# HGRN stage of a hybrid decoder layer: leaf products on VectorE, one sum per head placed by a block mask, level products of two heads in a row

**Profile.** One profiled execution on the slowest core, in us unless ns is written; L12 is line 12 of the kernel. 1 busy time (PEld: TensorE's weight loads), 2 busy tenths in 40 slices (PEclk: granted clock), 3 DMA queues, 4 the chain that ended last, 5 costly groups with the idle time before them and its releaser, 6 DMA issues. The chain is left out here.

```text
span 1626.0 us, 29384 instructions
## 1 busy us (share of the span) xinstructions
PE 1518.9 (93%) x11204; PEld 1210.3 (74%) x11204; DVE 960.7 (59%) x2575; ACT 796.9 (49%) x1112; POOL 497.1 (31%) x636
## 2 busy tenths in 40 slices
PE   6999999999899999999999879999999968999998
PEld 5788888877777777777777656767777746777776
DVE  4323221126676777677667668888888866544432
ACT  4424333235656456555645456666666644432320
POOL 2333323333356645654665500000000002212220
PEclk9999999999999999999999969999999988999999
DMA  8543344446111011110101142000000019865642
GB/s 296 211 156 127 114 148 155 156 181 202 71 54 39 34 40 60 33 41 34 59 34 41 50 160 97 27 27 27 14 27 14 14 60 307 267 214 180 222 155 70
DMA packets 82973, 171.50 MB, mean 105 GB/s; under 512 B 9234, under 2 KB 20242, under 8 KB 82834
## 3 DMA queue, kind: packets, MB, share of 16 engines
q1 hardware_dynamic: 82834, 169.62, 30.5%
HBM read 112.97 MB, written 56.62 MB: 104 GB/s over the span
## 5 line engine op out<-in xcount | busy, mean ns | idle before, releaser
L92 PE MATMUL h_banks<-h_w_hi,h_x_hi 128*128 128x512 f32 x1088 | 435.2, 400 | 20.5 <-DVE h_x_lo L669 13.0
L93 PE MATMUL h_banks<-h_w_lo,h_x_hi 128*128 128x512 f32 x1088 | 425.6, 391 | 0.0
L94 PE MATMUL h_banks<-h_w_hi,h_x_lo 128*128 128x512 f32 x1088 | 425.4, 391 | 0.0
L92 PEld LDWEIGHTS h_banks<-h_w_hi,h_x_hi 128*128 128x128 f32 x1088 | 205.4, 189 | 63.5 <-DVE h_x_lo L669 13.4
L94 PEld LDWEIGHTS h_banks<-h_w_hi,h_x_lo 128*128 128x128 f32 x1088 | 205.1, 189 | 43.8
L93 PEld LDWEIGHTS h_banks<-h_w_lo,h_x_hi 128*128 128x128 f32 x1088 | 205.6, 189 | 39.2
L145 POOL TENSOR_TENSOR h_stage_or_levels<-h_stage_or_levels,h_qk_or_hgrn 128x128 f32<-128x128 f32 x192 | 107.0, 557 | 228.8 <-ACT h_stage_or_levels L605 228.8
L1121 ACT ACTIVATE p_scores<-p_scores,p_nmx 128x256 f32<-128x256 f32 (+15 forms) x128 | 153.1, 1196 | 6.2 <-DVE p_nmx L1172 6.0
L1257 PE MATMUL p_ops<-p_V,p_WT 128*128 128x128 f32 x1088 | 147.7, 281 | 8.7 <-ACT p_WT L1130 8.3
L679 DVE TENSOR_REDUCE h_ss<-h_xs_sq_or_tok 128x8 f32<-128x512 f32 x34 | 21.7, 680 | 210.1 <-ACT h_xs_sq_or_tok L501 210.1
L1257 PEld LDWEIGHTS p_ops<-p_V,p_WT 128*128 128x128 f32 x1088 | 133.5, 194 | 15.8 <-ACT p_WT L1130 14.5
(11 more groups left out here) (220 smaller groups left out, 2688.7 us busy)
## 6 DMA issues: line engine op xcount, KB each, us to landing
h_stage_or_levels<-in_w_in SPq DMA_DIRECT2D x32, 512.0 KB, 6.5
h_xs_sq_or_tok<-in_xT SPq DMA_DIRECT2D x17, 512.0 KB, 5.9
h_qk_or_hgrn<-in_x SPq DMA_DIRECT2D x17, 512.0 KB, 5.9
tmp_xh_s<-h_x_hi SPq DMA_DIRECT2D x17, 512.0 KB, 3.6
tmp_xl_s<-h_x_lo SPq DMA_DIRECT2D x17, 512.0 KB, 4.7
h_x_hi<-tmp_xh_s SPq DMA_DIRECT2D x17, 512.0 KB, 3.7
h_x_lo<-tmp_xl_s SPq DMA_DIRECT2D x17, 512.0 KB, 4.6
f_xt<-in_x SPq DMA_DIRECT2D x16, 512.0 KB, 4.8
```

Of the source, the lines that this page charges most:

```text
L92: eng.matmul(out, x_hi[:, k, :], w_hi[:, k, :], start=(k == 0), stop=False)
L93: eng.matmul(out, x_hi[:, k, :], w_lo[:, k, :], start=False, stop=False)
L94: mm = eng.matmul(out, x_lo[:, k, :], w_hi[:, k, :], start=False, stop=(k == KD - 1))
```

**Old kernel.**

| | before |
|---|---|
| median of 3 runs | 1629.45 us (1625.3 to 1636.62) |
| span of the profiled execution | 1626.0 us |
| TensorE matmul busy (PE) | 1518.9 us, 93% |
| VectorE busy (DVE) | 960.7 us, 59% |
| ScalarE busy (ACT) | 796.9 us, 49% |
| GpSimd busy (POOL) | 497.1 us, 31% |
| 500 to 550 us of the span | PE 46.39, DVE 39.90, ACT 27.02, POOL 23.69 us busy, TensorE clock 1.00 |
| 700 to 750 us of the span | PE 48.30, DVE 35.70, ACT 30.38, POOL 28.14 us busy, TensorE clock 1.00 |

**Reference program.**

```python
hq = jax.nn.silu(hq)
f = lb + (1.0 - lb) * jax.nn.sigmoid(hf)
logf, hk = jnp.log(f), 1.0 - f
def step(S, inp):                       # one chunk of tokens
    qc, kc, lfc, vc = inp
    b = jnp.cumsum(lfc, axis=1)
    diff = b[:, :, None] - b[:, None, :]
    decay = jnp.exp(jnp.where(tri, diff, -jnp.inf))
    att = jnp.einsum('bthd,bshd,btshd->bhts', qc, kc, decay)
    o = jnp.einsum('bhts,bshv->bthv', att, vc) + jnp.einsum('bthd,bhdv->bthv', qc * jnp.exp(b), S)
    bC = b[:, -1]
    S_new = jnp.exp(bC)[..., None] * S + jnp.einsum('bshd,bshv->bhdv', kc * jnp.exp(bC[:, None] - b), vc)
    return S_new, o
```

**Patch.** The two leaf products of each half (queries with two slots, keys with two slots) move from GpSimd to VectorE, which does them after its differences, ahead of the output norm and the state update. A head's near levels are summed in one instruction over all 128 partitions; a multiply by a constant block mask puts the 32 columns of each strip into their place in a 128x128 block, and an add brings in the far levels and writes the attention block. TensorE's order is changed: the level products of heads 0 and 1 stand in a row, and so do those of heads 2 and 3, with quarters of the projections between them and the products that use the attention blocks. One more constant (64 KB) is loaded.

```diff
@@ decay_products, leaf_products
         pool.tensor_tensor(e_up, e_up, q_up, ALU.mult)
-        pool.tensor_tensor(e_lo, e_lo, k_lo, ALU.mult)
+        last = pool.tensor_tensor(e_lo, e_lo, k_lo, ALU.mult)
+    return last
+
+
+def leaf_products(dve, lv, q, k):
+
     n = q.shape[1]
-    pool.tensor_tensor(lv[:, LEAF_Q - n0:LEAF_QE + 1 - n0, :], lv[:, LEAF_Q - n0:LEAF_QE + 1 - n0, :],
-                       q[:, None, :].broadcast_to([P, 2, n]), ALU.mult)
-    return pool.tensor_tensor(lv[:, LEAF_K - n0:LEAF_KD + 1 - n0, :], lv[:, LEAF_K - n0:LEAF_KD + 1 - n0, :],
-                              k[:, None, :].broadcast_to([P, 2, n]), ALU.mult)
+    dve.tensor_tensor(lv[:, LEAF_Q:LEAF_QE + 1, :], lv[:, LEAF_Q:LEAF_QE + 1, :], q[:, None, :].broadcast_to([P, 2, n]), ALU.mult)
+    return dve.tensor_tensor(lv[:, LEAF_K:LEAF_KD + 1, :], lv[:, LEAF_K:LEAF_KD + 1, :], k[:, None, :].broadcast_to([P, 2, n]), ALU.mult)
...
+            sp.dma_start(place_mask[:, :, :], io["near_place"]).then_inc(s["mask_load"], 16)
...
             def q_columns(i):
                 act.wait_ge(s["qT_ps"], i + 1)
                 after(act, s["operands"], 2 * i)
+                after(act, s["leaf"], 2 * i)
...
@@ keep_pairs (VectorE)
                 dve.tensor_tensor(masked, near[h % 2], mask[:, :, :], ALU.mult).then_inc(s["masked"], 1)
+                dve.wait_ge(s["masked"], n + 1)
+                dve.tensor_reduce(near_sum, masked.rearrange("p l t -> p t l"), AX.X, ALU.add).then_inc(s["near_sum"], 1)
+                dve.wait_ge(s["near_sum"], n + 1)
+                dve.tensor_tensor(placed, near_sum[:, None, :].broadcast_to([P, P // BLK, BLK]), place_mask[:, :, :],
+                                  ALU.mult).then_inc(s["placed"], 1)
                 if n >= 2:
                     dve.wait_ge(s["av"], n - 1)
-                dve.tensor_copy(att[:, h % 2], far[h % 2]).then_inc(s["far"], 1)
-                dve.wait_ge(s["masked"], n + 1)
-                dve.wait_ge(s["far"], n + 1)
-                for j in range(0, P, BLK):
-                    last = dve.tensor_reduce(att[j:j + BLK, h % 2, j:j + BLK], masked[j:j + BLK].rearrange("p l t -> p t l"), AX.X, ALU.add)
-                last.then_inc(s["att"], 1)
+                dve.wait_ge(s["placed"], n + 1)
+                dve.tensor_tensor(att[:, h % 2], placed.rearrange("p j t -> p (j t)"), far[h % 2], ALU.add).then_inc(s["att"], 1)
...
+            def leaves(i):
+                for hf in range(2):
+                    dve.wait_ge(s["decay"], 2 * i + hf + 1)
+                    dve.wait_ge(s["qT"], i + 1)
+                    leaf_products(dve, lv[hf], half(qT, hf), half(kT, hf)).then_inc(s["leaf"], 1)
...
             differences(0, None)
+            leaves(0)
...
@@ step (VectorE)
                 if more:
                     cumulate(i)
                     differences(i, t)
+                    leaves(i)
                 o_norm(t)
                 carry(t, pt)
...
@@ levels, key_rows (TensorE)
                 pe.wait_ge(s["operands"], 2 * t + h // 2 + 1)
-                after(pe, s["far"], 4 * t + h - 1)
-                after(pe, s["masked"], 4 * t + h - 1)
+                pe.wait_ge(s["leaf"], 2 * t + h // 2 + 1)
+                after(pe, s["att"], 4 * t + h - 1)
...
-                pe.wait_ge(s["operands"], 2 * t + 2)
+                pe.wait_ge(s["leaf"], 2 * t + 2)
...
@@ step (TensorE)
                 group(i, p, 0)
                 group(i, p, 1)
                 levels(t, 0)
-                group(i, p, 3, (0,))
                 levels(t, 1)
+                group(i, p, 3, (0, 1))
                 out_rows(t, pt, 0)
                 head_columns(i, t)
-                group(i, p, 3, (1,))
+                group(i, p, 3, (2,))
+                out_rows(t, pt, 1)
                 levels(t, 2)
+                levels(t, 3)
                 key_rows(t)
-                out_rows(t, pt, 1)
-                group(i, p, 3, (2,))
-                levels(t, 3)
-                out_rows(t, pt, 2)
                 group(i, p, 3, (3,))
                 group(i, p, 2, (0,))
+                out_rows(t, pt, 2)
+                group(i, p, 2, (1,))
                 out_rows(t, pt, 3)
-                group(i, p, 2, (1,))
+                group(i, p, 2, (2,))
                 gains(t, pt)
-                group(i, p, 2, (2, 3))
+                group(i, p, 2, (3,))
```

More of the change, by code:

```diff
@@ L205, in pass_projections @@
         masked = late[:, 2048:2048 + NEAR * BLK].rearrange("p (l t) -> p l t", l=NEAR)
+        near_sum = late[:, 2048 + NEAR * BLK:2048 + (NEAR + 1) * BLK]
+        placed = late[:, 2560:2560 + P].rearrange("p (j t) -> p j t", t=BLK)
         att = late[:, 3072:3328].rearrange("p (b t) -> p b t", b=2)
@@ L211, in pass_projections @@
         mask = sb("mask", [P, NEAR, BLK])
+        place_mask = sb("place_mask", [P, P // BLK, BLK])
         wg = sb("wg", [P, KD])
@@ L229, in pass_projections @@
         s = {n: sem(n) for n in (
-            "consts", "ident", "eps", "lam_load", "lam", "lb_load", "lb", "lb_exp", "mask_load", "far",
+            "consts", "ident", "eps", "lam_load", "lam", "lb_load", "lb", "lb_exp", "mask_load", "near_sum", "placed", "leaf",
             "x_scaled", "x_hi", "x_lo", "x_tok", "x_ss", "x_root", "x_rs", "w_hi", "w_lo",
@@ L831, in step @@
                     differences(i, t)
+                    leaves(i)
                 o_norm(t)
                 carry(t, pt)
-            dve.wait_ge(s["mask_load"], 16)
+            dve.wait_ge(s["mask_load"], 32)
             for t in range(NP):
@@ L2022, in shape_constants @@
     near = np.stack([level[b:b + BLK, FAR:, b:b + BLK] for b in range(0, P, BLK)]).reshape(P, NEAR, BLK)
+    place = np.repeat(t[:, None] // BLK == np.arange(P // BLK)[None], BLK, axis=1).astype(np.float32).reshape(P, P // BLK, BLK)
     causal = np.zeros((P, 4 * P), np.float32)
@@ L2027, in shape_constants @@
     return {
-        "rope": rotary_table(), "level_mask": level, "near_mask": near, "causal": causal, "new_mask": new_mask, "is_map": is_map,
+        "rope": rotary_table(), "level_mask": level, "near_mask": near, "near_place": place, "causal": causal, "new_mask": new_mask, "is_map": is_map,
         "run_go": np.tile((t % DEC_T != 0).astype(np.float32)[None], (P, 1)),
```

**Forecast.** TensorE was taken to bound the HGRN stage; removing its waits, 16 x 1.78 = 28 us, less 3 us for a leftover wait and an extra mask load, gave 1629 - 25 = 1604 us, range 1593 to 1621.

**Outcome.** Change in run time: -0.84%.

| | after |
|---|---|
| median | 1616.13 us (1608.82 to 1619.98, 6 runs), beside 1628.6 us before (6 runs) |
| ratio to before | 0.9916, 95% interval 0.9894 to 0.9937 |
| span of the profiled execution | 1606.7 us |
| VectorE, GpSimd busy | 977.0 us, 453.7 us |

The kernel became 0.84% faster, about 13 us. That is within the range that was predicted, and half of the 25 us that were expected.

The account below looks back on a forecast made before the run.

Parts of the forecast that it names:

- What bounds the stage: HGRN stage: TensorE bounds the 32.0 us step, waiting 1.78 us a step for VectorE's sums and GpSimd's last leaf product.
- The price of the placing product: VectorE's chain per head: placing 0.28 us and adding 0.28 us, within 1.3 us, some 1.5 with hand-overs.
- the chain is hidden by the new order: TensorE's order: at least a quarter projection group lies between a pair of level products and the product that needs them.
- What the change could save: TensorE's two waits in the HGRN stage should go nearly whole: 16 x 1.78 = 28 us, less 3 us.
- The fold: VectorE's near-level sums: one sum over all partitions replaces four, saving 0.8 us a head, 3.2 us a step.
- The leaf products: Four a step move to VectorE at 0.69 us each, 2.8 us; GpSimd loses 5.2 us and ends before TensorE asks.
- The strongest way to the other side: Leaf products make VectorE's loop the bound: a step gains 1.0 us, kernel 1645 us; slower by over 1% had chance 0.05.

**Why the prediction was half right.**

**Main cause.** The change took out both waits of TensorE, and put in one new one. The placing product, which multiplies the sum of a head's near levels by the block mask, reads both operands from SBUF at a time when GpSimd is in a row of products of its own. In many steps it is then kept out until GpSimd pauses: 3.79 us in place of 0.29. That delays the first head's attention block, and TensorE waits 1.36 us for it. A step in which this happens (a held step; 12 of 16 in one profile, 5 of 16 in a second) takes 31.11 us, one in which it does not (a free step) 29.46 us, and one of the kernel before 31.88 us. With the sum in PSUM, so that the product reads one operand from each memory, all 64 placing products take 0.29 us and the kernel takes 1593.06 us instead of 1616.13: 23 of the 36 us that the idea was worth (1628.6 - 1593.06) were lost to this one operand. With the leaf products back on GpSimd, which lengthens its row, the same product was held for 6.6 us, again until GpSimd paused.

That the measured time lies in the predicted range is in part luck: the hold was in no term of the sum, and what it cost was made up in part by a gain without it that was larger than forecast, 36 us and not 25.

**What bounds the stage: right.** It was said that TensorE sets the time of a step and waits 1.78 us a step for VectorE's sums and GpSimd's last leaf product. With the sum in PSUM TensorE is busy for all of 441.9 us in 15 steps.

**The price of the placing product: the step that failed.** Placing and adding were taken as 0.28 us each, the mean of a copy from PSUM of the same size. That was right for the add (0.29 us) and not for the placing product. The placing product reads two SBUF operands and the copy reads none, and in the kernel before no instruction between a head's level products and its attention block did: the mask product read PSUM and SBUF, the copy PSUM, the sums one operand. The mean became 1.04 us, by 3.79 us in the first head of some steps. From there the sentence that the chain is hidden by the new order was wrong: two quarters of the projections, some 2.9 us, stand between the second head's level products and the first head's attention-times-value product, and 3.5 us more in VectorE's chain do not fit.

The Trainium skill, page "SBUF — State Buffer", section "Who interferes with whom", says that a VectorE instruction with two SBUF inputs contends with a GpSimd instruction that reads SBUF. The trace agrees: 3.79 us against 0.29 with one operand in PSUM. The same page of the Trainium skill, in its section "Summary: rules for kernel authors", says that the second of the two to issue blocks until the first finishes. Here a held placing product waited for more than one: after the one that started at 617.26 us six further GpSimd instructions started, and it ended only when GpSimd had to wait for its own result.

**What the change could save: too low.** TensorE's waits, 16 x 1.78 = 28 us, were the bound given. A free step saves 31.88 - 29.46 = 2.42 us, or 39 us in 16 steps. With the sum in PSUM and the old order of TensorE a step took 29.92 us; the new order gives 0.46 us on top, in busy time and not in waits. What in the order makes TensorE's work shorter was not taken apart, and 2.42 - 1.78 - 0.46 = 0.18 us a step are accounted for by neither.

**The fold: needless.** One sum over all partitions, placed by the mask, in place of four sums was to save 0.8 us a head. With a head's near levels summed strip by strip as before, in four sums, and the rest of the change kept, the kernel took 1593.73 us and TensorE's waits from 500 to 900 us were 0.4 us in all. So the old chain, which the prediction put at about 2.3 us, is hidden without the fold, once the leaf products are on VectorE and TensorE has its new order; there the fold brings the hold and nothing that can be seen. With TensorE's old order the fold was not undone, so what it is worth there is not shown.

**The leaf products: right.** Moving them to VectorE was to take GpSimd's last product off TensorE's path, at 0.69 us each on VectorE. They took 0.81 us on average, and TensorE did not wait for them. The move also shortens the row of GpSimd products that holds the placing product: with the leaf products back on GpSimd the hold was 6.6 us and the kernel took 1695.82 us, a part of it through a lower granted clock (last section). What the move is worth without the hold was not measured.

**The strongest way to the other side: not seen.** It was that VectorE's loop becomes the bound through the leaf products. With the sum in PSUM VectorE is busy for 324.87 of 441.9 us and TensorE never waits for it.

**What stays open.** Of two placing products that begin at the same place in GpSimd's row, 0.24 us into a product, one goes through in 0.36 us and one is held for 3.79 us. Two profiles of the changed kernel had 12 and 5 held steps of 16, with 1608.8 and 1599.3 us. What decides it shows in no row. Nor is every VectorE instruction with two SBUF operands held through GpSimd's row. The leaf products have two as well, and those of the second half run one by one in turn with GpSimd's products; each takes somewhat longer (0.94 us where the first half's take 0.69, and 0.91 us on GpSimd where 0.46 is usual), and none waits for the end of the row:

```profile
607.31 0.69 DVE L153 TENSOR_TENSOR h_stage_or_levels<-h_stage_or_levels,h_qk_or_hgrn 128x512 f32<-128x512 f32 x1
...
609.81 0.94 DVE L153 TENSOR_TENSOR h_stage_or_levels<-h_stage_or_levels,h_qk_or_hgrn 128x512 f32<-128x512 f32 x1 [1.21 <-ACT h_stage_or_levels L613]
...
610.16 0.91 POOL L145 TENSOR_TENSOR h_stage_or_levels<-h_stage_or_levels,h_qk_or_hgrn 128x128 f32<-128x128 f32 x1
```

No kernel had the leaf products moved alone, with the old order and without the fold. So how much of the gain is theirs, and how much needs the fold or the order beside them, stays open.

**What to carry to other kernels.**

Before pricing a new VectorE instruction by one of the same size, look at where its operands lie and what GpSimd does at that moment; an operand in PSUM can be worth more than a shorter chain. A duration of many times the median in one line (3,797 ns against 292, with a mean of 1,042) was here a wait inside the instruction, which VectorE's own idle time does not show, so ask for least, median and most. And undo a change part by part: here the part that cost the gain was the one that the order of TensorE and the moved leaf products had already made needless.

**What the hardware showed that was not expected.**

GpSimd seems to be kept out in the same way: its first product of a step takes 2.7 us in the changed kernel, and most others in the row take 0.46 us. VectorE's last differences and its first two leaf products run one after another at that time (606.1 to 608.6 us). No run tests this alone, and TensorE did not wait for it.

TensorE's granted clock fell in the kernel with the longest waits. With the leaf products on GpSimd TensorE waited 4.1 us in every step, and the clock came down towards the end of each of these waits: in the step whose wait ended at 660.3 us it was 0.50 (1.2 GHz) from 660 to 663.2 us, and 1.00 (2.4 GHz) from 663.3 to 690 us. Over the stage it was 0.93, and 5,088 matmul records took 514.97 us of busy time. With the sum in PSUM it did not wait, the clock was 1.00 (2.4 GHz), and 5,078 records took 477.95 us. So some 37 us of that kernel's stage are slower work of TensorE, beside 65.5 us of waits. In the changed kernel, with waits of 1.4 us, the clock stayed at 1.00.
